# Half-size gate and up products: where VectorE takes the sum u2

**Profiler page.** How to read it: one execution, slowest core, us unless ns; L and a number is a source line. 1 busy time by engine, 2 the same in 40 slices (tenths; PEclk the granted TensorE clock), 3 DMA queues, 4 the chain that set the end, 5 groups by cost and what they waited for, 6 DMA issues and landing times.

```text
span 1291.9 us, 24804 instructions
## 1 busy us (share of the span) xinstructions
PE 1266.9 (98%) x10305; PEld 1238.3 (96%) x10305; DVE 888.9 (69%) x1277; ACT 542.4 (42%) x853; POOL 37.4 (3%) x64
## 2 busy tenths in 40 slices
PE   9999999999999999999999999999999999989997
PEld 8999999999999998999999999899999999989996
DVE  6746687698888887422596567967898888871225
ACT  6432125555444445422453412364644444452222
POOL 3000002000000000000030000100000000000000
PEclk9999999999999999999999999999999999999999
DMA  9122225203333332121352222242223333232221
GB/s 305 53 67 82 66 67 168 82 29 95 91 99 99 99 99 91 65 90 59 123 167 82 83 67 66 73 162 66 82 74 98 97 95 98 65 101 65 89 90 70
DMA packets 144566, 120.16 MB, mean 93 GB/s; under 512 B 5624, under 2 KB 141064, under 8 KB 144200
## 3 DMA queue, kind: packets, MB, share of 16 engines
q1 hardware_dynamic: 141408, 108.97, 27.2%
q0 software_dynamic: 2752, 9.05, 2.3%
q10 hardware_dynamic: 296, 0.56, 0.1%
HBM read 113.87 MB, written 4.69 MB: 92 GB/s over the span
## 4 chain that ended last, share of the span: by engine, by line
PE 92%; DVE 3%; DMA 2%; ACT 1%; issue 1%; SPq 0%; DVEq 0%; ACTq 0%
PE ps L650 20%; PE ps L652 20%; PE ps L651 20%; PE ps L1055 9%; PE ps L1056 8%; PE ps L1057 8%; DMA w_raw<-in_w_in 1%; PE ps L682 1%; PE ps L817 1%; PE ps L844 1%; PE ps L860 1%; DMA w_raw<-in_w_down 1%; DVE r_pre L1569 1%; PE ps L904 1%; PE ps L779 1%
## 5 line engine op out<-in xcount | busy, mean ns | idle before, releaser
L1492 DVE TENSOR_TENSOR w_lo<-w_raw,w_hi 128x1024 fp32r<-128x1024 f32 (+1 forms) x144 | 165.1, 1161 | 184.3 <-ACT w_hi L1124 184.0
L1055 PE MATMUL ps<-t_hi,g_whi 128*128 128x272 f32 x896 | 260.5, 291 | 2.5 <-ACT g_whi L1354 0.8
L1056 PE MATMUL ps<-t_hi,g_wlo 128*128 128x272 f32 x896 | 258.7, 289 | 0.0
L1057 PE MATMUL ps<-t_lo,g_whi 128*128 128x272 f32 x896 | 258.1, 288 | 0.0
L650 PE MATMUL ps<-h_hi,w_hi 128*128 128x272 f32 x832 | 247.2, 297 | 0.7 <-DVE evac L1575 0.4
L652 PE MATMUL ps<-h_lo,w_hi 128*128 128x272 f32 x832 | 239.9, 288 | 0.0
L651 PE MATMUL ps<-h_hi,w_lo 128*128 128x272 f32 x832 | 239.6, 288 | 0.0
L1124 ACT ACTIVATE w_hi<-w_raw 128x1024 fp32r<-128x1024 f32 (+1 forms) x144 | 142.5, 1007 | 167.4 <-DMA w_raw<-in_w_down 132.2
L650 PE MATMUL ps<-f_hi,w_hi 128*128 128x272 f32 x704 | 204.5, 291 | 7.9 <-DVE f_lo L2002 6.4
L652 PE MATMUL ps<-f_lo,w_hi 128*128 128x272 f32 x704 | 203.9, 290 | 0.0
L651 PE MATMUL ps<-f_hi,w_lo 128*128 128x272 f32 x704 | 203.9, 290 | 0.0
(11 more groups left out here) (209 smaller groups left out, 2060.1 us busy)
## 6 DMA issues: line engine op xcount, KB each, us to landing
w_raw<-in_w_in SPq DMA_DIRECT2D x52, 512.0 KB, 3.7
w_raw<-in_w_down SPq DMA_DIRECT2D x36, 512.0 KB, 3.4
g_blk<-in_w_gate SPq DMA_DIRECT2D x64, 256.0 KB, 3.1
g_blk<-in_w_up SPq DMA_DIRECT2D x64, 256.0 KB, 3.2
w_raw<-in_w_out SPq DMA_DIRECT2D x16, 512.0 KB, 3.4
w_raw<-in_w_gate SPq DMA_DIRECT2D x12, 512.0 KB, 3.8
w_raw<-in_w_up SPq DMA_DIRECT2D x12, 512.0 KB, 3.6
w_raw<-in_w_down SPq DMA_DIRECT2D x16, 256.0 KB, 2.7
```

What stands on the lines that cost most here:

```text
L1055: pe.matmul(out, wh, t_hi[i][:, k, :], start=begins and k == 0, stop=False, skip_group_check=True)
L1056: pe.matmul(out, wl, t_hi[i][:, k, :], start=False, stop=False, skip_group_check=True)
L1057: mm = pe.matmul(out, wh, t_lo[i][:, k, :], start=False, stop=(k == 3), skip_group_check=True)
L1492: vec.tensor_tensor(w_lo[s][:, 0:nk, :], w_raw[s][:, 0:nk, :], w_hi[s][:, 0:nk, :], ALU.subtract)\
```

**Timings so far.**

| what | value |
|---|---|
| time, median of 3 (lowest to highest) | 1294.1 us (1292.7 to 1294.79) |
| span of the profiled execution | 1291.9 us (its own time is not listed apart from the three) |
| TensorE matmul busy | 1266.9 us, 98% of the span |
| VectorE busy | 888.9 us, 69% |
| ScalarE busy | 542.4 us, 42% |
| chain that ended last | TensorE 92%, VectorE 3%, DMA 2%, ScalarE 1% |
| matmuls of the half-size products (L1055 to L1057) | 2,688, mean 288 to 291 ns |
| sums u2 (L1962) | 32, median 434 ns |
| low parts of the blocks (L1951) | 224, mean 685 ns |

**Task.**

```python
def layer(x, ...):
    ...
    x = x + rmsnorm(m, g_post_mix)
    h = rmsnorm(x, g_pre_ffn)
    f = jax.nn.silu(h @ w_gate) * (h @ w_up)
    x = x + rmsnorm(f @ w_down, g_post_ffn)
    return x, ...
```

**Patch.** In the loop over the groups VectorE takes u2 of the group directly behind c21 of the group before. The low part of the next group's first weight block, A11B11, comes behind u2 instead of ahead of it. No instruction is added or removed.

```diff
                     m = n + 1
                     if n:
                         out_c21(n - 1)
+                    sum_u2(n)
                     if m < GROUPS:
                         low_part(m, A11B11)
-                    sum_u2(n)
-                    if m < GROUPS:
                         sum_block(m, 4)
                         low_part(m, S2T2)
                         low_part(m, S3T3)
```

**Effect.** Change in run time: -0.64%.

| | before | after |
|---|---|---|
| median time, 4 runs each (lowest to highest) | 1294.44 us (1292.7 to 1294.84) | 1285.26 us (1284.42 to 1286.25) |
| ratio, 95% interval | | 0.9936 [0.9924, 0.9947] |
| span of the profiled execution | 1291.9 us | 1282.6 us |
| TensorE matmul busy | 1266.9 us | 1260.1 us |
| VectorE busy | 888.9 us | 890.2 us |

The kernel is 9.2 us faster, and the span shows the same difference, 9.3 us. The profiled execution after took 1284.42 us in all. The granted clock of TensorE is 0.996 in both profiled executions, so it is no part of the difference.

A forecast was written before the change was run, and what follows sets the result against it. TensorE, 98% busy, was taken to bound the half-size products. Gaps of 7.0 us, half of 2.0 us for stretched matmuls and 1.1 us for first groups made about 9 us: 1294.1 - 9 = 1285.1 us, range 1283.2 to 1288.8.

The forecast's parts named there:

- Each gap lies on the path that sets the end: Half-size products: TensorE, 98% busy, is the bound, so all of the about 9 us won lies on its path.
- The size of the sum: Gaps ahead of S1T1: 7.0 us, half of up to 2.0 us, and 1.1 us, about 9 us won.
- 28 held-up weight loads of 0.25 us: Ahead of S1T1 in 14 groups of each of two layers: closing these gaps wins 7.0 us.
- half of the stretched first matmuls: S1T1's first matmul, 0.36 us instead of 0.29: up to 28 x 0.07 = 2.0 us, of which half was taken.
- the first groups: First group of each layer: two more held-up weight loads of 0.6 us, 1.1 us to win.
- u2 cannot start at once behind c21: VectorE: u2 waits for c21 just ahead, starting about 0.1 us after its end; an independent instruction starts 0.08 us before.
- 0.2 us to spare: Ahead of S1T1: u2's signal reaches TensorE near 380.32, S1T1 would start at 380.55, so the gap should close.
- The feared new limit: Groups with gated products: 0.3 us shorter groups make VectorE the bound, with 30 new 0.3 us waits, about 1303 us; slower: 0.03.

**Why the prediction was right.**

**The main cause.** In 30 groups TensorE's half-size product S1T1 had to wait until VectorE had taken the sum u2 out of the bank on which S1T1 is accumulated, and u2 stood behind a 0.68 us instruction whose result nobody needed yet. With u2 ahead of it, the step from the matmul before into S1T1 fell from 0.34 to 0.13 us, the held-up weight loads of the half-size products from 8.6 us to 0.5 us, and the two stages of half-size products from 347.4 to 337.8 us in sum. The kernel went from 1294.44 to 1285.26 us. That it is this wait and nothing of VectorE's order as such is shown from two sides: with VectorE's old order but TensorE taking the product A12B21 ahead of S1T1, so that u2 was ready in time, the kernel took 1284.3 us; with u2 put 0.60 us later still, it took 1312.05 us against 1293.52, 18.5 us for 30 gaps that each grew by about 0.6 us.

**Each gap lies on the path that sets the end: right.** The prediction took every gap ahead of S1T1 at its full size, because TensorE is 98% busy. The stages lost 9.6 us and the span 9.3 us. The other stretches of the span kept their lengths within 0.4 us.

**The size of the sum: right, with two terms off that partly cancel.** Predicted were 7.0 us for 28 held-up weight loads of 0.25 us, 1.0 us for half of the stretched first matmuls and 1.1 us for the first groups, 9 us in all. With u2 moved in the first groups alone each stage was 0.6 us shorter, 1.2 us in sum. That leaves 8.4 us for the other 28 gaps, 0.30 us each, where the prediction had 8.0. From the last matmul of the product before to the second of S1T1 the time was 0.54 us (380.42 to 380.96) and is 0.25 us (379.22 to 379.47). The trace of before splits it: over the 28 gaps, against the usual step of 0.126 us, the first matmul of S1T1 started 6.3 us late in sum (0.22 us each, less than the 0.25 us by which its weight load was held up), and its successor 2.0 us more (0.07 us each). So the stretch of the first matmul counts in full, not by half, and the hole was put 0.7 us too high. That the forecast of 1285.1 us came within 0.2 us is in part luck: the two errors partly cancel, and the runs after lie up to 1.8 us apart.

**u2 cannot start at once behind c21: right, and it did not matter.** u2 waits until the output block c21 of the group before is taken, because c21 still reads the old u2. It started 0.13 us after c21's end (378.46 to 378.59), while the low part behind it, which does not wait for u2, started 0.08 us before u2's end (379.03 to 378.95). VectorE stood idle for 4.0 us in sum ahead of the 32 sums u2, 0.3 us before. The prediction reckoned with about 0.1 us of delay, 0.17 us more VectorE time in each group (its two rows give 0.11 + 0.08 = 0.19 us, the trace after 0.13 + 0.08 = 0.21) and 0.2 us to spare ahead of S1T1. The spare time is smaller if it is read from the weight load, which the view of the waits shows as held up. Before, and then after:

```profile
380.73 0.19 PEld L1055 LDWEIGHTS ps<-t_hi,g_whi 128*128 128x128 f32 x1 [0.24 <-issue]
```

```profile
379.22 0.19 PEld L1055 LDWEIGHTS ps<-t_hi,g_whi 128*128 128x128 f32 x1
```

Before, u2 ended at 380.61; the weight load of S1T1 started 0.12 us behind that, and its first matmul 0.15 us (380.76). With u2 put later it was 0.15 us too (348.53 to 348.68). After, u2 ends at 379.03: by the matmul (379.35) 0.17 us are left, by the weight load (379.22) 0.07 us. The Trainium skill's page "Perfetto Trace Analysis" (DVE / Act Engine Instruction) says that the profiled end of a VectorE instruction is where it pushes its semaphore update, which reaches the other engines only after that; the 0.12 to 0.15 us seen here agree. The Trainium skill's page "VectorE: DVE Perf Modes" (The DRAIN you can't avoid) reports of a chain of copies that "the semaphore costs nothing extra here"; here an instruction that waits for the one just ahead of it started 0.13 + 0.08 = 0.21 us later than one that does not, and no run of this case repeats the copies.

**The feared new limit came in one place only.** The strongest way to end slower was that VectorE becomes the bound in the shorter groups, above all those with gated products. VectorE's waits for TensorE ahead of c21 in these 16 groups, before and then after:

```profile
DVE evac L1984 <- PE ps L1057: 12.4, 16, 1.1
```

```profile
DVE evac L1984 <- PE ps L1057: 8.8, 16, 1.1
```

So there was room left, 0.55 us per group on average where it had been 0.78 us. It ran out once: in one group A11B11 waited for VectorE's gated product, and its first matmul started 0.25 us behind its neighbour (403.37 to 403.62) instead of 0.13.

**What looked like another cause.** VectorE's wait for ScalarE's high parts fell by 9.3 us, from 23.6 to 14.3, the same number as the gain. With TensorE's order changed instead it fell to 0.9 us and 18.4 us of another wait came in its place, at the same time of the kernel (1284.3 us). VectorE does the same work in stages that are 9.6 us shorter, so its idle time as a whole has to fall by about as much, whatever the cause; how it is shared among the waits says nothing of the end. The equality with the gain was no evidence.

**What to carry to other kernels.**

Where the bounding engine has one short hole in every round, look for the instruction on the other engine that its next step waits for, and put that instruction ahead of everything that is not needed yet; count in full how much earlier it ends, less the delay of a wait on its new predecessor. Either side can be moved: taking u2 earlier or the waiting product later gave the same 9 us. A drop in another engine's idle time that matches the gain is not yet its cause.

**What was not expected of the hardware.**

- In the view of the weight loads' waits the hole had no releaser ("issue", 28 of the 30 places), and in the first groups a wrong one, ScalarE's high part of a weight block with 1.1 us in 2 places: with u2 taken earlier in the first groups alone, these two were gone. Only when u2 was put still later, and the hole grew to 0.97 us, did the view of the matmuls' waits name u2 (20.6 us in 30 places), and even then the weight loads' waits were put down to ScalarE (14.5 us) and to "issue" (12.2 us). A hole of a few tenths of a microsecond between overlapping matmuls has to be read from the starts in the timeline and from the program's waits.
- The first matmul behind such a hole is itself longer, 0.36 us against 0.29 us, and its successor starts 0.20 us behind it (380.76 to 380.96) instead of 0.13. So each of these holes cost about 0.07 us more than the delay of the first start. Behind the hole the weight load started 0.03 us ahead of its matmul (380.73 and 380.76), without a hole 0.13 us ahead (379.22 and 379.35); that this is why the matmul is longer is not shown.
